# Two transformer blocks on one core: weight rounding, bank emptying and norm steps in another order, and causal masks added on the whole array

## The edit

In the residual projections of the norms ScalarE rounds the weight chunk after next ahead of the norm's own steps, and the rotary angles start one weight chunk earlier. VectorE scales the second chunk's banks between norm steps (`norm_scaled`). `late=4` leaves the remainder products of the first four tiles of a chunk for later in the same chunk. The key operand takes the place of each query operand tile as soon as the last query product has used it. The recurrence's first output chunk is loaded and rounded earlier, and the second is multiplied after the mixer alone. The masks are added with two matmuls on 128 rows by 256 columns per score group, in place of pairs on 64 rows by 128 columns. Half of the output is turned before the last product.

```diff
@@ constant_table
-    half, pair = P // 2, np.zeros((P, PAIR_COLS), np.float32)
...
+    ident, mask = t[:, C_IDENT:C_IDENT + P], t[:, C_MASK:C_MASK + P]
+    return np.concatenate([t, ident, np.zeros((P, P), np.float32), mask, mask], axis=1)
@@ the mixer's list
         for u in range(UNITS):
             early = u < UNITS // 2
+            if u == UNITS - 1:
+                MIXER.append(("cut", 0))
...
-        MIXER.append(("cut",))
-        mix_units = iter([("mix", c, b, k) for k in range(DT - 2) for c in range(2) for b in range(2)])
+        MIXER.append(("cut", 1))
+        mix_units = iter([("mix", 0, b, k) for k in range(DT - 2) for b in range(2)])
@@ sync_program, load_w
-                    h = (1, 1, 2)[i - r_first]
-                    for s in due(seen, ("rec_out", 1, 2), ("rec_sums", h), ("rec_sums", 2) if i - r_first == 1 else None):
+                    h = (1, 2, 2)[i - r_first]
+                    for s in due(seen, ("rec_out", 1, h), ("rec_sums", h)):
@@ tensor_program, product(..., late=0)
-                        for s in due(seen, ("lo", i)):
-                            e.wait_ge(*s)
-                        e.matmul(bank, wl[:, k, c], hi[k], start=False, stop=False)
+                        if n >= late:
+                            for s in due(seen, ("lo", i)):
+                                e.wait_ge(*s)
+                            e.matmul(bank, wl[:, k, c], hi[k], start=False, stop=False)
...
+                    for k, b in [(k, b) for k in order[:late] for b in both] if n == late - 1 else ():
+                        for s in due(seen, ("lo", i)):
+                            e.wait_ge(*s)
+                        ins = e.matmul(bank_at(pos + b)[:, :], wl[:, k, b * P:(b + 1) * P], hi[k], start=False, stop=False)
@@ ffn, fox_q, fox_o
-                        product(u, H_hi, H_lo, hi_of, lo_of)
+                        product(u, H_hi, H_lo, hi_of, lo_of, late=4 if part == 0 and j in (1, 2) else 0)
...
+                        **({"tiles_of": "queries", "late": 4} if i == where["fox_q"][-1] else {}))
...
+                product(i, O_hi, O_lo, lambda k: ("fox_o_hi", k), lambda k: ("fox_o_lo", k), late=4 if i == where["fox_o"][2] else 0)
@@ fox_scores
-                start = 0
-                for i in FOX_TILES[x]:
-                    n = (i + 1) * P
-                    for half in range(2):
-                        for hh in range(2):
-                            r = slice(FOX_DIM * hh, FOX_DIM * hh + FOX_DIM)
...
-                            ins = e.matmul(score_bank[hh][:, start + i * P:start + n], pair_r[r, half * P:(half + 1) * P],
-                                           pair_r[r, (2 + half) * P:(3 + half) * P], start=False, stop=half == 1, skip_group_check=True)
-                    start += n
+                c = 2 * P if len(FOX_TILES[x]) == 2 else P
+                for hh in range(2):
...
+                    ins = e.matmul(score_bank[hh][:, start - 2 * P:start], masks_r[:, 0:P], masks_r[:, c:c + 2 * P], start=False, stop=True,
+                                   skip_group_check=True)
@@ mix_o, rms_products
-                product(i, mix_hi, mix_lo, mix_event(("mla_hi", "rhi")), mix_event(("mla_lo", "rlo")), c >= 2, True,
-                        range(MIXED, DT) if c < 2 else range(DT))
+                product(i, mix_hi, mix_lo, mix_event(("mla_hi", "rhi")), mix_event(("mla_lo", "rlo")), c >= 1, True,
+                        range(MIXED, DT) if c < 1 else range(DT))
...
-                product(u, *raw_of(1), stop=False, order=range(2), tiles_of="rms")
+                product(u, *raw_of(1), stop=False, order=range(3), tiles_of="rms")
                 rms_spread(1)
@@ the end
+            def turn_out(half):
...
             for j, i in enumerate(where["ple_gate"]):
                 take(i)
+                if j == DT // 2 - 1:
+                    turn_out(0)
                 product(i, *raw_of(2), by_bank=j == DT // 2 - 1)
...
+            turn_out(1)
@@ scalar_program, residual
-                    if (rms == 1 or n_ln is not None) and i == where[name][-1]:
+                    if n_ln == 3 and c in (2, 3):
+                        angle_curves(c == 3)
+                    if rms == 1 and i == where[name][-1]:
                         cut(i + 2)
                     if c % parts == parts - 1:
+                        if n_ln is not None:
+                            cut(i + 2)
...
-                            if n_ln == 3 and d in (5, 7):
-                                angle_curves(d == 7)
@@ scalar_program, fox_q
+                for d in range(DT) if i == where["fox_q"][-1] else ():
+                    operand_hi(("h", "kv"), d, col_at(1, 2), col_at(1, 3), ("tile_used", "queries", d), ("kv_cols",))
...
-            for d in range(DT):
-                operand_hi(("h", "kv"), d, col_at(1, 2), col_at(1, 3), ("used", where["fox_q"][-1]), ("kv_cols",))
@@ vector_program, normalise
+                    if d in (5, 6) and n < 3:
+                        norm_scaled(n, 1, d - 5, Q[2 + d - 5] if n == 1 else prod_ring[d - 5])
@@ vector_program, residual
+                    if n_ln == 3 and c == 1:
+                        angles()
+                    if n_ln == 3 and c == 2:
+                        angles_cosine()
...
-                            if n_ln == 3 and d == 3:
-                                angles()
-                            if n_ln == 3 and d == 5:
-                                angles_cosine()
@@ vector_program, ffn
+                        if norm is not None and part == 0 and j == 1:
+                            cut(g)
+                            cut(u)
+                            cut(u + 1)
@@ vector_program, the attention's list: a weight remainder is taken after the step it stood before
+            begun = None
             for step in FOX:
                 if step[0] == "lin":
                     if step[1] != where["fox_o"][1]:
-                        take(step[1])
...
+                        begun = step[1]
+                    continue
...
+                if begun is not None:
+                    take(begun)
```

More of the change, by code:

```diff
@@ L36 @@
 C_COLS = 1283
-PAIR_COLS = 4 * P
+MASK_COLS = 4 * P
 def constant_table():
@@ L195, in program @@
         fgate_lo = at("forget_w_lo", DT * P, F32R, off + 18 * S * 4)[0]
-        pair_r = at("pair_masks", PAIR_COLS, F32R, off + 21 * S * 4)[0]
+        masks_r = at("masks", MASK_COLS, F32R, off + 21 * S * 4)[0]
         cst = at("constants", C_COLS, F32)[0]
@@ L650, in sync_program @@
                     e.dma_start(x_home[:, :], stream_spill).then_inc(*mark(spill_loaded, "x_back"))
-                if i == where["ffn2_gate0"][0]:
+                if i == where["ffn2_down0"][0]:
                     for s in due(seen, ("rms_low", 1, DT - 1)):
@@ L674, in sync_program @@
                         load_forget(p)
-            for i in range(TT):
-                for s in due(seen, ("o", i, 0), ("o", i, 1)):
-                    e.wait_ge(*s)
-                e.dma_start(out[0, i * P:(i + 1) * P, :], o_nat[:, i, :]).then_inc(*mark(out_stored, "out"))
+            for half in range(2):
+                for i in range(TT):
+                    c = slice(half * S, (half + 1) * S)
+                    for s in due(seen, ("o", i, half)):
+                        e.wait_ge(*s)
+                    e.dma_start(out[0, i * P:(i + 1) * P, c], o_nat[:, i, c]).then_inc(*mark(out_stored, "out"))
             for s in due(seen, ("out",)):
@@ L696, in take, with product @@
                     mod_sum(summed_at[FIRST_STEPS + i])
-            def product(i, hi, lo, hi_of, lo_of, start=True, stop=True, order=None, before=(), tiles_of=None, by_bank=False):
-                _, kt, n, _ = plan[i]
+            def product(i, hi, lo, hi_of, lo_of, start=True, stop=True, order=None, before=(), tiles_of=None, by_bank=False, late=0):
+                _, kt, m, _ = plan[i]
                 wh, wl, pos = w_tile(i, False), w_tile(i, True), place_of[i]
                 order = list(order or range(kt))
-                both = range(n // P)
-                for ks, bs in [(order, (b,)) for b in both] if by_bank else [((k,), both) for k in order]:
+                both = range(m // P)
+                for n, (ks, bs) in enumerate([(order, (b,)) for b in both] if by_bank else [((k,), both) for k in order]):
                     for k, b in [(k, b) for k in ks for b in bs]:
@@ L718, in product @@
                         ins = e.matmul(bank, wh[:, k, c], lo[k], start=False, stop=stop and last)
+                        if n < late:
+                            continue
                         if last and stop:
                             ins.then_inc(*mark(bank_full, "full", pos + b))
[L721 removed]
+                        elif tiles_of is not None and b == both[-1]:
                             ins.then_inc(*mark(tile_used, "tile_used", tiles_of, k))
[L723 removed]
+                        elif last and b == both[-1]:
```

(76 more changed lines are left out.)

29 lines of the change are left out of this document (12 added, 17 removed).

## What the kernel has to compute

```python
def first_block(x, c, ...):
    c_act = jax.nn.silu(c)
    for l in range(DEPTH):                       # 2
        sh1, sc1, g1, sh2, sc2, g2 = jnp.split(c_act @ w_ada[l] + b_ada[l], N_MOD, axis=-1)
        h = modulate(x, sh1, sc1)
        if l < N_A:                              # layer 0
            y = short_conv_mixer(h, conv_w_in[l], conv_w[l], conv_w_out[l])
        else:                                    # layer 1: keys, values, forget gates from the stream
            k, v, log_fcum = shared_kv(x, c, w_ada_kv, b_ada_kv, w_k, w_v, w_f, b_f)
            y = forgetting_attention(h, attn_w_q[j], k, v, log_fcum, attn_w_o[j])   # causal, 16 heads of 64
        x = layer_norm(DEEPNORM_ALPHA * x + g1[:, None, :] * y, ln1_g[l], ln1_b[l])
        h = modulate(x, sh2, sc2)
        y = swiglu(h, ffn_w_gate[l], ffn_w_up[l], ffn_w_down[l])
        x = layer_norm(DEEPNORM_ALPHA * x + g2[:, None, :] * y, ln2_g[l], ln2_b[l])
    return x

def second_block(x, p, positions, ...):
    h = rms_norm(x, g_mix[l])
    z = h @ w_in[l]
    c_q, c_kv, k_r, hq, hf_f, hf_b, hi, hg = jnp.split(z, IN_SPLITS, axis=-1)
    a = mla(c_q, c_kv, k_r, cos, sin, ...)       # 4 heads, rotary part
    r = hgrn2(hq, hf_f, hf_b, hi, hg, ...)       # gated recurrence, both ways, in chunks of 64
    x = x + jnp.concatenate([a, r], axis=-1) @ w_o[l]
    h = rms_norm(x, g_ffn[l])
    x = x + (jax.nn.silu(h @ w_gate[l]) * (h @ w_up[l])) @ w_down[l]
    gate = jax.nn.sigmoid(rms_norm(x, g_ple[l]) @ w_ple_gate[l])
    return x + gate * (p[l] @ w_ple_proj[l])
```

## Baseline

| what | value |
|---|---|
| median of 3 runs | 2099.65 us |
| the profiled execution, its own time | 2102.8 us |
| its span | 2101.0 us |
| mean granted clock of TensorE | 0.983 |
| TensorE busy | 2003.7 us (95%), 9857 matmuls |
| VectorE busy | 1065.8 us (51%) |
| ScalarE busy | 710.7 us (34%) |
| GpSimd busy | 362.0 us (17%) |

### Profiler output for the unedited kernel

The page is one execution under the profiler, slowest core; times in us unless marked ns, Lnnn a source line. Parts: engine busy times, 40 slices in busy tenths (PEclk is TensorE's granted clock), DMA queues, the critical chain, the costliest instruction groups (busy, mean ns, idle before and its releaser), DMA issues. The chain is left out here.

```text
span 2101.0 us, 24197 instructions
## 1 busy us (share of the span) xinstructions
PE 2003.7 (95%) x9857; PEld 1638.9 (78%) x9857; DVE 1065.8 (51%) x1436; ACT 710.7 (34%) x964; POOL 362.0 (17%) x284
## 2 busy tenths in 40 slices
PE   5999999999999999999999999999988999999998
PEld 4888778888877777687888877886666778888887
DVE  5656874554567454573232246645676442222244
ACT  3222322122234544443212233445543332212342
POOL 2202340000033210242100122301111121001110
PEclk9999999999999999999999999999989999999999
DMA  9554365565432231123233223321004142232231
GB/s 335 201 200 160 101 221 185 193 222 184 132 106 87 82 101 61 44 78 101 81 105 115 69 77 106 101 74 57 11 1 141 41 131 90 90 121 93 63 126 41
DMA packets 186625, 237.61 MB, mean 113 GB/s; under 512 B 8696, under 2 KB 167170, under 8 KB 186258
## 3 DMA queue, kind: packets, MB, share of 16 engines
q1 hardware_dynamic: 184768, 234.94, 33.8%
q10 hardware_dynamic: 1746, 1.11, 0.2%
HBM read 231.80 MB, written 4.24 MB: 112 GB/s over the span
## 5 line engine op out<-in xcount | busy, mean ns | idle before, releaser
L1859 DVE TENSOR_TENSOR w_lo<-w_raw,w_hi 128x2048 fp32r<-128x2048 f32 (+2 forms) x170 | 367.3, 2161 | 486.6 <-ACT w_hi L1334 478.8
L712 PE MATMUL bank<-operand_hi,w_hi 128*128 128x512 f32 x1464 | 576.9, 394 | 8.2 <-DVE scratch L2331 4.3
L715 PE MATMUL bank<-operand_hi,w_lo 128*128 128x512 f32 x1464 | 573.8, 392 | 2.6 <-DVE w_lo L1859 2.6
L718 PE MATMUL bank<-operand_lo,w_hi 128*128 128x512 f32 x1464 | 572.8, 391 | 0.0
L1334 ACT ACTIVATE w_hi<-w_raw 128x2048 fp32r<-128x2048 f32 (+2 forms) x170 | 297.3, 1750 | 299.9 <-PE bank L718 191.1
L712 PEld LDWEIGHTS bank<-operand_hi,w_hi 128*128 128x128 f32 x1464 | 277.0, 189 | 67.7 <-issue 6.1
L715 PEld LDWEIGHTS bank<-operand_hi,w_lo 128*128 128x128 f32 x1464 | 277.3, 189 | 60.1 <-DVE w_lo L1859 3.5
L718 PEld LDWEIGHTS bank<-operand_lo,w_hi 128*128 128x128 f32 x1464 | 277.2, 189 | 58.8 <-DVE operand_lo L1933 0.5
L715 PE MATMUL bank<-hidden_hi,w_lo 128*128 128x512 f32 x664 | 261.6, 394 | 11.9 <-DVE w_lo L1859 11.9
L712 PE MATMUL bank<-hidden_hi,w_hi 128*128 128x512 f32 x664 | 262.5, 395 | 2.0 <-ACT w_hi L1334 2.0
L718 PE MATMUL bank<-hidden_lo,w_hi 128*128 128x512 f32 x640 | 251.6, 393 | 0.0
(11 more groups left out here) (382 smaller groups left out, 2381.0 us busy)
## 6 DMA issues: line engine op xcount, KB each, us to landing
mod_raw<-in_w_ada_dram SPq DMA_DIRECT2D x42, 1024.0 KB, 5.9
w_raw<-in_ffn_w_gate_dram SPq DMA_DIRECT2D x22, 1024.0 KB, 5.4
w_raw<-in_ffn_w_up_dram SPq DMA_DIRECT2D x22, 1024.0 KB, 5.3
w_raw<-in_conv_w_in_dram SPq DMA_DIRECT2D x12, 1024.0 KB, 5.2
w_raw<-in_ffn_w_down_dram SPq DMA_DIRECT2D x16, 768.0 KB, 4.4
w_raw<-in_w_in_dram SPq DMA_DIRECT2D x12, 1024.0 KB, 5.3
w_raw<-in_w_gate_dram SPq DMA_DIRECT2D x11, 1024.0 KB, 5.4
w_raw<-in_w_up_dram SPq DMA_DIRECT2D x11, 1024.0 KB, 5.3
```

The lines of the kernel that those rows point to most:

```text
L712: e.matmul(bank, wh[:, k, c], hi[k], start=first, stop=False)
L715: e.matmul(bank, wl[:, k, c], hi[k], start=False, stop=False)
L718: ins = e.matmul(bank, wh[:, k, c], lo[k], start=False, stop=stop and last)
L1859: e.tensor_tensor(w_lo[i % 2][:, 0:n], w_raw[i % 3][:, 0:n], w_hi[i % 2][:, 0:n].bitcast(F32), ALU.subtract).then_inc(*mark(lo_cut, "lo", i))
```

## On the chip

The edit saved 2.2% of the run time.

The changed kernel took 2055.13 us (median of 4 runs, 2051.09 to 2058.46) against 2100.12 us before (median of 4 runs, 2099.45 to 2100.92): ratio 0.9782, 95% interval 0.977 to 0.9795. That is 45 us less, where 21 were forecast. The profiled execution is the one of 2057.46 us; its span is 2055.6 us, 45.4 us less than before.

A forecast was written before the change was run, and what follows sets the result against it. TensorE, busy 95% of the span, was taken to bound the kernel. Terms of 7.5 + 1.5 + 4 + 3 + 3 + 3 + 3 + 1 = 26 us were cut to 21, giving 2079 us, range 2068 to 2091.

The forecast's parts named there:

- 7.5, 1.5, 4, 3 and 3: Gains in us: fourth-norm down projection, wait ahead of L712, first banks of products, forget-gate product, slow clock at these stops.
- 3 us for the clock: At the stops of TensorE expected to go: some time at the slow clock won as well, 3 us.
- 1.5 us booked: Wait of 4.3 us ahead of L712, for banks VectorE empties after the rms root: earlier cuts and later spread save perhaps 1.5.
- 7 to 8 us booked: Down projection ahead of the fourth norm: 6.7 us wait and about 2 us of slow matmuls, less 1 us.
- 1 us off for the angles still in the way: Fourth norm: 1 us deducted from the gain because the rotary angles still delay a cut.
- 2 to 4 us booked: Attention masks: two 256-column matmuls take 0.4 to 0.5 us instead of 0.67 per group, three groups in each of eight pairs.
- 3 us booked: Output projection after the mixer: first weight chunk loaded and rounded earlier, 4 us; fewer recurrence fillers may take 1 back.
- The discount: Whole kernel: waits usually move in part to the next one, so the sum of 26 us was taken as 21.
- cuts late by two chunks: Slower case, chance 0.03: early angles or later second weight chunk hold VectorE and ScalarE back two weight chunks; 2106 us.
- 1 was booked for turning half of the output earlier: End: half the output turns before the last product, costing TensorE 2.9 us there, leaving about 1 behind; net 1 us.

## Review

### Why the prediction was wrong

The direction and the kind of gain were right: TensorE bounded the kernel before, and what counted was its waits. The time fell from 2100.1 to 2055.1 us, and the forecast was 2079, range 2068 to 2091. The main cause is that the stops of TensorE that the change removed were worth more than twice what was booked for them: 19 us in the sum (7.5, 1.5, 4, 3 and 3), and 44 us gained at the norms and in the attention, by the times of the same VectorE steps in both traces. The sum priced the stops at their idle rows, with 3 us for the clock besides, and had no term for the load of `p`, for VectorE's order in the attention and for several smaller stops. Six parts, each put back alone into the changed kernel, moved the work behind them by 9.1 us (an early load in the weight queue), 11.7 (rotary angles ahead of weight rounding), 6.4 (banks scaled late), 6.1 (VectorE's order in the attention), 5.0 (keys after queries) and 0.4 (masks), 38.7 in all. They were undone one at a time, and the 38.7 is not a share of the 45: the load cost 9.1 when undone, in a stretch that had gained 6.1.

**A part with no term in the sum: 6.1 us.** The diff makes VectorE finish an attention step before it takes the remainder of the next weight chunk. I had read TensorE's wait ahead of the probability turns (4.0 us in 3 waits, behind VectorE) and not asked which line of the diff touches it. With that order alone put back the 4.0 us came back, and the work at the end of the attention stood 6.1 us later. That kernel took 2057.1 us, only 2 more than the changed one, since in its profiled execution the second block, which the edit doesn't touch, took 349.1 us against 357.4.

**A wait credited to the wrong edit: 1.5 us booked, 6.1 gained, 9.1 lost when undone.** The prediction gave the 4.3 us ahead of the last feed-forward's second chunk to earlier cuts and a later spread, and discounted them. The row named VectorE, but VectorE waited for a weight remainder, this for ScalarE's rounding, this 7.6 us for the load of `w_up`, and this for the load of `p` in front of it in the same queue, which held its place for 41.4 us. Moving that one load took the wait away. With it put back, and the edits I had credited kept, the wait was 5.7 us and the kernel took 2064.1 us.

**Idle rows taken as the price of a stop.** I added the rows and 3 us for the clock in all. The stretch with the 4.3 us wait gained 6.1. The forget gates' waits of 1.6 us inside the product were 3.4 us by the starts of the matmuls, and with the keys written after the queries again 2.9 us in the rows moved the work by 5.0. A stop costs the row, the part of the last matmul's drawn length (0.39 us in the trace) beyond the 0.227 us at which the next one starts when nothing stops it, the slower first matmuls behind it, and often matmuls at the lower clock: the ten microseconds from 1700, around that wait of 4.3 us, had a granted clock of 0.83. The row holds only the first of these; the rest is counted as busy. The Trainium skill says in Perfetto Trace Analysis, section "Identifying the Most-Contended Engine", that matmul busy time is a poor measure of the distance to the roofline, because matmuls are pipelined. This trace agrees: of the 45.4 us that the span lost, 13.6 came out of TensorE's busy time (2003.7 to 1990.1), though only 80 short mask matmuls of 9857 were left out, whose groups did not get shorter.

**The fourth norm: 7 to 8 us booked, 11.8 gained.** The term took the stop of 6.7 us and 2 for the clock, but the row of waits for weight remainders had 14.5 us in 8 waits, and another of those (1.1 us, 1.4 by starts) lay in the same projection. And I took 1 us off for the angles still in the way. They are no longer: in the kernel before, VectorE's angle steps ran while GpSimd summed (5.44 of 5.80 us busy), and after, with GpSimd idle, they are three times as short. VectorE's timeline of the kernel before:

```profile
1254.22 1.45 DVE L2077 CAST scratch<-scratch 128x512 f32<-128x512 int32 x1
1255.71 1.41 DVE L2080 TENSOR_SCALAR scratch<-scratch,constants 128x512 f32<-128x512 f32 x1
1257.15 1.38 DVE L2083 TENSOR_SCALAR scratch<-scratch 128x512 f32<-128x512 f32 x1
1258.56 1.37 DVE L2086 TENSOR_SCALAR scratch<-scratch 128x512 f32<-128x512 f32 x1
1259.96 2.14 DVE L2090 SCALAR_TENSOR_TENSOR scratch<-scratch 128x512 f32<-128x512 f32 x3
1262.14 0.43 DVE L2094 TENSOR_SCALAR scratch<-scratch 128x512 f32<-128x512 f32 x1
```

and of the changed kernel:

```profile
1205.31 0.42 DVE L2108 CAST scratch<-scratch 128x512 f32<-128x512 int32 x1
1205.77 0.49 DVE L2111 TENSOR_SCALAR scratch<-scratch,constants 128x512 f32<-128x512 f32 x1
1206.29 0.43 DVE L2114 TENSOR_SCALAR scratch<-scratch 128x512 f32<-128x512 f32 x1
1206.75 0.43 DVE L2117 TENSOR_SCALAR scratch<-scratch 128x512 f32<-128x512 f32 x1
1207.21 2.14 DVE L2121 SCALAR_TENSOR_TENSOR scratch<-scratch 128x512 f32<-128x512 f32 x3
1209.39 0.43 DVE L2125 TENSOR_SCALAR scratch<-scratch 128x512 f32<-128x512 f32 x1
```

The chain of angles takes 4.5 us instead of 8.3. The step of three (2.14 us in both) had begun before the change when GpSimd had ended, at 1259.6. With the old order of angles and cuts put back for this norm alone, the two stops (7.8 us) and the slow steps beside GpSimd came back, the work moved 11.7 us and the kernel took 2066.8 us.

**The masks: 2 to 4 us booked, 0.4 found.** The price of the old group was read from its first mask matmul, which starts while the score matmuls still run. From the first score matmul to the next product, three groups took 3.50 us before and 3.78 after, and all 24 groups 28.2 and 30.2. With the old masks alone put back the kernel took 2050.9 us, no more than the changed one. On 64 rows the two heads' matmuls ran side by side (their starts lie 0.007 us apart in the trace), and that was as good as fewer matmuls on 128 rows. The Trainium skill, TensorE: Matmul & The Clock Gate, section "Part 3: Packing small matmuls — row/col tiling", says that matmuls in different row tiles run concurrently; the starts agree with it.

**The second block: 3 us booked, -0.6 in the profiled execution, -0.7 to 7.7 in the others.** The term was 4 us for a weight chunk of the output projection rounded earlier, less 1 for fewer filler products in the recurrence. The projection's share came: the waits of 1.0, 1.6 and 1.9 us for weights are gone, and the piece from the mixer's end on took 31.2 us where it had taken 37.2; all seven traces with the new order gain 5.9 to 7.5 us there. A wait of 3.0 us behind GpSimd at the block's first norm, which had no term, is gone too, worth 2.7 to 3.1. But the attention and recurrence between them became longer in all seven, by 1.6 to 9.6 us, at a granted clock of 0.93 to 0.95 against 0.97 before; in the changed kernel it was 9.6, with a wait of 3.1 us behind the recurrence's output where 1.0 had stood. At the clock of the kernel before (0.96 over the whole stretch, with the 64-row masks put back) the block gained 6.9 us. No run undid the mixer's part alone: how much of the loss is the fewer fillers and how much the clock stays open.

**The discount.** From a sum of 26 I took 5 off because waits often move on. In part they did: new after the change are waits of 1.6 and 1.4 us behind GpSimd at the first norm, 1.2 in place of 3.0 at the second block's first norm, and 2.1 more behind the recurrence's output. That is near the 5 us, so the discount was not the step that failed; without it the sum was 26, still 19 short. The way to a slower kernel that I named, cuts late by two chunks, did not show: no wait for a weight remainder or a weight rounding is left in the list.

Not separated by a run are 3.3 us at the first norm (1.4 to 3.3 in the seven traces; waits of 2.8 and 2.1 us for weights are gone there, and 1.6 and 1.4 behind GpSimd are new), 1.3 ahead of the second, about 5 of the 6.9 at the third (two stretches at half clock, near 881 and 949 us, are gone), and 1.5 at the end, where 1 was booked for turning half of the output earlier.

### What to carry to other kernels

Follow each wait back until it reaches something that has no wait of its own, and look at the queue that issues the loads: the engine named in TensorE's row may be the fourth in line. Price a stop of TensorE by the starts of its matmuls on either side, not by the idle row. Give every hunk of a diff a row or say that it has none; two of the large misses here, VectorE's order in the attention (6.1 us) and the load of `p` (9.1 us when undone), were parts of the change with no term. Where executions of one kernel differ by as much as the part under test, compare the same steps just before and just behind the part, and look which untouched stretch makes up the rest of the total.

### What the runs showed of the hardware

- The four VectorE cast and tensor-scalar steps of the angles, 128x512 in float32, took 1.37 to 1.45 us while GpSimd's additions ran, 0.42 to 0.49 us alone, and 1.37 to 1.47 again with the old order put back; additions on GpSimd took 1.29 to 1.49 us. Beside a tensor-scalar step on GpSimd, two other such VectorE steps in the kernel before took 0.63 and 0.65 us. The Trainium skill, GPSIMD Engine Reference, section "Specifications", names the SBUF interfaces shared with VectorE, with contention for some kinds of VectorE step; for these four steps this case gives it a price, a factor of three.
- A stop of TensorE of 6.7 us was followed by matmuls 0.43 us apart instead of 0.227 until 1269.7 us, over 5 us: in 1260 to 1270 the granted clock was 0.51, that is 1.2 GHz, against 2.4. It had waited since 1257.3.
- The same kernel's executions differed by up to 8 us (2057 and 2065 with the banks scaled late; 2060 and 2068 with the early load; 2051 to 2058 the changed kernel). The mean granted clock was lower in the longer ones: 0.984 against 0.987 and 0.990, 0.985 against 0.986 and 0.987, and 0.985 against 0.988. One and the same stretch of 1915 matmuls in the second block took 349.1 us at 0.97 and 357.4 at 0.94.
